# The final expert item's down projection in plain fp32, with its tables and the residual rows moved

### What does this kernel compute?

```python
def swiglu(x, w_g, w_u, w_d):
    return (jax.nn.silu(x @ w_g) * (x @ w_u)) @ w_d
...
    for e in range(N_EXPERTS):
        y = y + combine[..., e:e + 1] * swiglu(x, w_g[e], w_u[e], w_d[e])
...
        x = layer_norm(ALPHA * x + f, p['ln2_g'][l], p['ln2_b'][l])
```

### What does the change do?

The final item's four split pieces of the down projection are multiplied as plain fp32 from the landed weights and the unsplit hidden features (hlast), so ScalarE and VectorE split nothing for them. The tables about the final item's rows are built by VectorE at the end of item two, and the small matmul with them runs at the start of the final item. The residual rows are made four steps at the end of item one and four at the end of item two. The closing normalization is reordered: ScalarE takes its sums earlier for two tiles and normalizes these two, VectorE does the other two, and each tile waits for its own store.

```diff
             for tt in range(TT):
                 sp.wait_ge(y_added, 2 * tt + 2)
-                sp.dma_start(xd[tt * P:(tt + 1) * P], X[:, tt, :]).then_inc(z_stored, 16)
-            for tt in (3, 0, 1, 2):
-                if tt == 3:
-                    sp.wait_ge(out_pool, 1)
+                sp.dma_start(xd[tt * P:(tt + 1) * P], X[:, tt, :]).then_inc(z_stored[tt], 16)
+            for tt in (0, 1, 3, 2):
+                if tt >= 2:
+                    sp.wait_ge(out_pool, TT - tt)
...
+            def hidden_whole(b):
+
+                act.wait_ge(h_tr, final * N_BLK + (b + 1))
+                n = blk(b)
+                nc.scalar.activation(hlast[:, 2 * b:2 * b + n, :],
+                                     bank[B_HT[b % 2]][:, 0:n * CAP].rearrange("p (a n) -> p a n", a=n),
+                                     ACT.Copy).then_inc(ht_hi, 1)
+
+            def moments(tt):
+
+                x = X[:, tt, :]
+                act.wait_ge(y_added, 2 * tt + 2)
+                if tt > 0:
+                    act.wait_ge(sum_done, 2 * tt)
+                nc.scalar.activation(junk, x, ACT.Copy, accum_out=mom[:, tt, 0:1]).then_inc(sum_done, 1)
+                act.wait_ge(sum_done, 2 * tt + 1)
+                nc.scalar.activation(mom[:, tt, 1:2], mom[:, tt, 0:1], ACT.Copy, scale=-1.0 / D).then_inc(mean_done, 1)
+                act.wait_ge(mean_done, tt + 1)
+                nc.scalar.activation(junk, x, ACT.Square, bias=mom[:, tt, 1:2],
+                                     accum_out=mom[:, tt, 2:3]).then_inc(sum_done, 1)
...
                 if p % 2 == 0 and 2 <= p < 10:
-                    hidden_high(p // 2 - 1, final)
-                e_split(p + ESPL, final)
+                    hidden_whole(p // 2 - 1)
+                if p + ESPL <= N_SPLIT_LAST:
+                    e_split(p + ESPL, final)
...
+                if p == 9:
+                    moments(0)
+            hidden_whole(4)
+            moments(1)
+            hidden_whole(5)
...
-            def item(j, first=False):
+            def item(j, begun=2):
...
                     e_low(p + ESPL, j)
-                    if first and p >= 6:
-                        residual_base(p - 6)
-                if first:
-                    for i in range(5, 8):
+                if begun < 2:
+                    for i in range(4 * begun, 4 * begun + 4):
                         residual_base(i)
-                    last_slots()
+                if begun == 1:
+                    last_tables()
                 e_low(0, j + 1)
...
-                if p % 2 == 0 and 2 <= p < 10:
-                    hidden_low(p // 2 - 1, final)
-                e_low(p + ESPL, final)
+                if p + ESPL <= N_SPLIT_LAST:
+                    e_low(p + ESPL, final)
+                if p == 6:
+                    last_slots()
                 if p >= 5:
                     add_rest(p - 5)
...
             dve.wait_ge(y_added, 2 * TT)
-            spread(0, X[:, TT - 1, :])
+            for i, tt in enumerate((3, 2)):
+                spread(i, X[:, tt, :])
             turn_std(0)
-            dve.wait_ge(z_stored, 16 * TT)
-            scale_rows(0, X[:, TT - 1, :]).then_inc(out_pool, 1)
+            turn_std(1)
             affine_out(0)
-            turn_std(1)
             affine_out(1)
-            turn_std(2)
+            for i, tt in enumerate((3, 2)):
+                dve.wait_ge(z_stored[tt], 16)
+                scale_rows(i, X[:, tt, :]).then_inc(out_pool, 1)
             zs = ybuf[2]
...
-            dve.wait_ge(out_pool, 1)
-            spread(1, zs)
-            affine_out(2)
-            scale_rows(1, zs).then_inc(last_ready, 1)
+            dve.wait_ge(out_pool, 2)
+            spread(2, zs)
+            scale_rows(2, zs).then_inc(last_ready, 1)
...
             pool.wait_ge(rows_free, 1)
+            pool.wait_ge(rt_last, 1)
...
-            pe.wait_ge(rt_last, 1)
-            for tt in range(TT):
-                ins = mm(bank[7][:, 0:4], sel_last[:, tt, :], about[:, tt, :], start=(tt == 0), stop=(tt == TT - 1))
-            ins.then_inc(about_mm, 1)
...
+                    if what == "dn" and not more:
+                        if p in SPLIT:
+                            o = SPLIT.index(p)
+                            raw, (slot, n_in) = raw_slot(o), (in_e[o % ERING], landed(o, j))
...
+                        pe.wait_ge(slot, n_in)
+                        for kk in range(kn):
+                            k = k0 + kk
+                            ins = mm(out, hlast[:, k, :], cols(raw, kk), start=(k == 0), stop=(k == last - 1))
```

More of the change, by code:

```diff
@@ L81 @@
 ERING, ESPL = 6, 4
+N_SPLIT_LAST = 10
 AHEAD = 3
@@ L295, in build_trunk @@
         eh = at("eh", [P, 2, 2 * P], F32)
+        o_ht = here()
         hth = at("hth", [P, F_SPLIT, CAP], F32R)
+        hlast = at("hlast", [P, FET, CAP], F32, o_ht)
         htl = at("htl", [P, F_SPLIT, CAP], F32R)
@@ L307, in build_trunk @@
         ybuf = [rows[:, :], xg32[:, :, :].rearrange("p k n -> p (k n)"), yrows[:, :]]
-        junk = eraw[:, ERING - 1, 0:D]
+        junk = at("junk", [P, D], F32, o + 2 * EW * 4)[:, :]
         bank = [ctx.enter_context(nc.psum_tensor(f"bank{i}", [P, 512], F32)) for i in range(8)]
@@ L368, in build_trunk, with own_std @@
         rt_last, about_mm, rt_slots = sem("rt_last"), sem("about_mm"), sem("rt_slots")
-        y_added, z_stored, base_in = sem("y_added"), sem("z_stored"), sem("base_in")
+        y_added, base_in = sem("y_added"), sem("base_in")
+        z_stored = [sem(f"z_stored{tt}") for tt in range(TT)]
         sum_done, mean_done, out_sd = sem("sum_done"), sem("mean_done"), sem("out_sd")
+        sd_own = sem("sd_own")
         out_rs = sem("out_rs")
         rows_free = sem("rows_free")
+        def own_std(i):
+            return rstd[:, (TT - 1, TT - 2, TT - 1)[i]:(TT, TT - 1, TT)[i]]
         ident = cst[:, C_ID:C_ID + P]
@@ L853, in _ @@
                     nc.scalar.activation(begun[:, :], eps[:, 0:1], ACT.Copy).then_inc(rows_free, 1)
[L854 to L866, removed]
+                if p == 9:
[3 more added lines that the diff above has]
+            hidden_whole(5)
+            for tt in range(2):
                 act.wait_ge(sum_done, 2 * tt + 2)
@@ L869, in _ @@
                                      scale=1.0 / D).then_inc(out_sd, 1)
+            for tt in range(2):
                 act.wait_ge(out_rs, tt + 1)
-                act.wait_ge(z_stored, 16 * TT)
-                nc.scalar.activation(x, x, ACT.Identity, scale=rstd[:, tt:tt + 1],
+                act.wait_ge(z_stored[tt], 16)
+                nc.scalar.activation(X[:, tt, :], X[:, tt, :], ACT.Identity, scale=rstd[:, tt:tt + 1],
                                      bias=nmr[:, tt:tt + 1]).then_inc(out_norm, 1)
[L874 to L878, removed]
+            for i in range(3):
+                act.wait_ge(ln_mv, 3 * TT + i + 1)
+                nc.scalar.activation(own_std(i), mv[:, i, 1:2], ACT.Sqrt, bias=eps[:, 0:1]).then_inc(sd_own, 1)
         @block.vector
@@ L1178, in _ @@
             step(V.tensor_tensor(mixk[:, 1, :], etmp[:, 1, :], mixk[:, 0, :], ALU.mult))
[L1180 to L1191, removed]
@@ L1192, in _, with last_tables @@
-            dve.wait_ge(sel_mm, 2)
-            for tt in range(TT):
-                ins = V.tensor_scalar(sel_last[:, tt, :], slot_no[:, :], place[:, tt:tt + 1], None, ALU.is_equal)
-            ins.then_inc(rt_last, 1)
+            def last_tables():
+                step(V.tensor_scalar(lastb[:, :], end[:, 7:8], float(CAP), -float(CAP), ALU.mult, ALU.add))
+                step(V.tensor_scalar(dist[:, :, :], rowk[:, :, :], lastb[:, 0:1], None, ALU.subtract))
+                V.tensor_tensor(place[:, :], dist[:, 0, :], dist[:, 1, :], ALU.max)
+                step(V.tensor_scalar(inl[:, :, :], dist[:, :, :], 0.0, None, ALU.is_ge))
+                V.tensor_tensor(grow[:, :, :], rowk[:, :, :], inl[:, :, :], ALU.mult)
+                V.tensor_copy(about[:, :, 0], cst[:, C_TOK:C_TOK + TT])
+                V.memset(about[:, :, 2:4], 1.0)
+                step(V.tensor_tensor(wlast[:, :, :], mixk[:, :, :], inl[:, :, :], ALU.mult))
+                V.tensor_tensor(wrest[:, :, :], mixk[:, :, :], wlast[:, :, :], ALU.subtract)
+                V.tensor_tensor(about[:, :, 1], wlast[:, 0, :], wlast[:, 1, :], ALU.add)
+                step(V.tensor_tensor(grow[:, :, :], rowk[:, :, :], grow[:, :, :], ALU.subtract))
+                V.tensor_copy(gidx[:, :, :], grow[:, :, :])
+                for tt in range(TT):
+                    ins = V.tensor_scalar(sel_last[:, tt, :], slot_no[:, :], place[:, tt:tt + 1], None, ALU.is_equal)
+                ins.then_inc(rt_last, 1)
@@ L1235, in last_slots @@
             def last_slots():
+                dve.wait_ge(about_mm, 1)
+                step(V.tensor_copy(mslot[:, :], bank[B_XG[0]][:, 0:4]))
                 tok, valid = mslot[:, 0:1], mslot[:, 2:3]
@@ L1270, in _ @@
             e_low(3, 0)
```

(40 more changed lines are left out.)

### Where does the old version spend its time?

The page is one execution under the profiler, slowest core; times in us unless marked ns, Lnnn a source line. Parts: engine busy times, 40 slices in busy tenths (PEclk is TensorE's granted clock), DMA queues, the critical chain, the costliest instruction groups (busy, mean ns, idle before and its releaser), DMA issues.

```text
span 1643.9 us, 20032 instructions
## 1 busy us (share of the span) xinstructions
PE 1586.4 (97%) x7315; PEld 1266.4 (77%) x7315; DVE 1151.1 (70%) x1339; ACT 807.0 (49%) x1095; POOL 171.1 (10%) x112
## 2 busy tenths in 40 slices
PE   8999999999999999999999999799999999999994
PEld 7877777888888888878777778577777777777772
DVE  6888846584434333288888674799788898888886
ACT  5344442252322222253444422657777777777763
POOL 0410005142000000004100051110000000000030
PEclk9999999999999999999999999899999999999997
DMA  5222222325454233222312235199999999999994
GB/s 211 77 93 74 77 102 90 103 74 203 146 198 147 103 119 99 98 69 77 103 65 77 78 116 205 75 341 377 388 375 367 374 372 388 372 364 372 372 394 158
DMA packets 133521, 324.52 MB, mean 197 GB/s; under 512 B 8188, under 2 KB 19836, under 8 KB 132944
## 3 DMA queue, kind: packets, MB, share of 16 engines
q1 hardware_dynamic: 124432, 290.27, 49.4%
q0 software_dynamic: 5872, 21.84, 3.4%
q10 hardware_dynamic: 3152, 11.54, 1.8%
HBM read 297.06 MB, written 27.26 MB: 197 GB/s over the span
## 4 chain that ended last, share of the span: by engine, by line
PE 91%; DVE 3%; DMA 2%; ACT 2%; issue 1%; SPq 0%; POOL 0%; DVEq 0%; ACTq 0%; POOLq 0%
PE bank L1475 15%; PE bank L1476 15%; PE bank L1477 15%; PE bank L1760 8%; PE bank L1762 8%; PE bank L1761 8%; PE bank L1514 4%; PE bank L1515 4%; PE bank L1513 4%; PE bank L1768 3%; PE bank L1739 1%; PE bank L1587 1%; PE bank L1600 1%; PE bank L1572 1%; DMA eraw<-expert_dn 1%
## 5 line engine op out<-in xcount | busy, mean ns | idle before, releaser
L890 DVE TENSOR_TENSOR wlo<-raw,whi 128x1024 fp32r<-128x1024 f32 x170 | 239.1, 1409 | 206.7 <-ACT whi L563 206.3
L1475 PE MATMUL bank<-xth,whi 128*128 128x512 f32 (+1 forms) x976 | 381.4, 391 | 1.7 <-DVE wlo L890 1.7
L1476 PE MATMUL bank<-xtl,whi 128*128 128x512 f32 (+1 forms) x976 | 370.6, 380 | 0.0
L1477 PE MATMUL bank<-xth,wlo 128*128 128x512 f32 (+1 forms) x976 | 370.4, 380 | 0.0
L1115 DVE TENSOR_TENSOR ewlo<-eraw,ewhi 128x2048 fp32r<-128x2048 f32 x132 | 302.1, 2290 | 67.1 <-ACT ewhi L759 66.0
L759 ACT ACTIVATE ewhi<-eraw 128x2048 fp32r<-128x2048 f32 x132 | 252.2, 1911 | 50.9 <-PE bank L1762 46.8
L563 ACT ACTIVATE whi<-raw 128x1024 fp32r<-128x1024 f32 x170 | 178.5, 1051 | 137.0 <-PE bank L1515 123.9
L1475 PEld LDWEIGHTS bank<-xth,whi 128*128 128x128 f32 x976 | 184.0, 188 | 50.6 <-issue 8.5
L1476 PEld LDWEIGHTS bank<-xtl,whi 128*128 128x128 f32 x976 | 184.1, 189 | 36.8 <-issue 3.8
L1477 PEld LDWEIGHTS bank<-xth,wlo 128*128 128x128 f32 x976 | 183.8, 188 | 35.3
L1760 PE MATMUL bank<-ewhi,xgh 128*128 128x512 f32 (+1 forms) x440 | 170.0, 386 | 2.9 <-DVE xgl L1201 2.9
(11 more groups left out here) (292 smaller groups left out, 2388.9 us busy)
## 6 DMA issues: line engine op xcount, KB each, us to landing
eraw<-expert_gu SPq DMA_DIRECT2D x121, 1024.0 KB, 8.9
raw<-dense_w SPq DMA_DIRECT2D x170, 512.0 KB, 3.5
eraw<-expert_dn SPq DMA_DIRECT2D x44, 1024.0 KB, 10.9
eplain<-expert_dn SPq DMA_DIRECT2D x22, 768.0 KB, 12.4
item_rows<-zero POOLq DMA_DIRECT2D x8, 1024.0 KB, 4.9
rows<-item_rows ACTq DMA_DIRECT2D x10, 512.0 KB, 6.4
item_results<-yrows ACTq DMA_DIRECT2D x10, 512.0 KB, 6.6
lngb<-lnrow SPq DMA_DIRECT2D x3, 1024.0 KB, 5.8
```

The lines of the kernel that those rows point to most:

```text
L890: V.tensor_tensor(wlo[:, g % SPL, :], raw[:, g % RAW, :], whi[:, g % SPL, :], ALU.subtract).then_inc(lo_done, 1)
L1475: mm(out, wh, xh, start=first, stop=False)
L1476: mm(out, wh, xl, start=False, stop=False)
L1477: return mm(out, wl, xh, start=False, stop=last)
```

### What were the times without the change?

| what | value |
|---|---|
| time, median of 3 runs | 1645.86 us (1643.87 to 1646.38) |
| the profiled execution's own time | 1645.74 us |
| its span | 1643.9 us |
| TensorE busy, share of the span | 1586.4 us, 97% |
| VectorE busy | 1151.1 us, 70% |
| ScalarE busy | 807.0 us, 49% |
| chain that ended last: TensorE, VectorE, DMA, ScalarE | 91%, 3%, 2%, 2% |

### What did the forecast say?

It took TensorE's waits for hidden rows to bound the first items, and VectorE, with additions paced by gathers, the end. Routing 0, first items 3 and final item 4 sum to 7 us, so 1639 us, range 1634 to 1643.5.

### What happened to the run time?

About level: a run takes 0.41% less time than it did.

The changed kernel takes 1638.82 us as the median of 5 runs (1635.54 to 1640.16), beside 1645.73 us for the kernel before (5 runs, 1643.21 to 1646.38). The ratio is 0.9959 with a 95% interval of 0.9945 to 0.9974: 6.9 us less, between 4.3 and 9.1.

What follows compares the result with a forecast made beforehand.

Steps and rivals of the forecast that it cites:

- 3 us in the first items: First two items: moving the eight residual steps to the item ends removes TensorE's waits for hidden rows; net about 3 us.
- 4 us at the end: Final item and closing normalization: earlier residual additions and a shorter closing together gain about 4 us.
- later reloads of the weight ring: After the ends of items one and two: later ring reloads may give back some gain; no size given.
- room for 4.9 and 7.6 us more of VectorE's work: Ends of items one and two: moved work takes 4.9 and 7.6 us, nearly fitting beside TensorE's about 17 us queue.
- the tables bring nothing: Routing ahead of item one: tables and small matmul lie in waiting or idle time, so removing them gains 0.
- the residual additions would end about 2 us earlier: Final item: VectorE loses four splits of 2.28 us, so additions end about 2 us earlier, still paced by gathers.
- A closing 2 to 3 us shorter: After the last residual addition: VectorE had 23 us; the new order has some 20 to 21 us.
- TensorE is not last: Final item: TensorE's last matmul ends at 1620.6 us, while VectorE works on to 1636.07 us.
- The projection in plain fp32 is longer: Final item's down projection: plain fp32 costs TensorE about 3 us more for the 16 steps that change.
- The way to a slower kernel: Final item: TensorE idles, its clock falls, the projection runs there, ending some 15 us later: about 1651 us; slower 0.05.

### Why was the prediction right, and where it missed?

The forecast was 1639 us out of 3 us in the first items and 4 us at the end; measured were 1638.82 us, 6.9 us less than the kernel before. The main cause was among its steps, with the smaller of the two shares. That the sum came out within 0.2 us is in part luck, as two of its terms missed in opposite directions.

- **Main cause.** In the kernel before VectorE made the eight residual steps (1.22 us each) between the splits of item one, and TensorE waited 3.73 us in all for the hidden rows behind them. With the steps moved to the ends of items one and two these waits are gone. Shown by three runs: with the residual rows alone put back into item one, the changed kernel went from 1638.82 to 1642.88 us and the three waits returned at 1.26, 1.84 and 0.64 us; with almost all of their work left out of the kernel before, it took 1641.06 us beside 1645.02 us; and with the move alone made to the kernel before it took 1637.99 us beside 1645.37 us.
- **A net gain of about 3 us in the first items was too small.** It is 4.1 us by putting the rows back. The forecast took something off for later reloads of the weight ring. They gave nothing back in item two, which became 0.7 us shorter (49.1 us, not 49.84), and in item three at most 0.4 us (49.5 us in three of the profiles, 49.1 in the others). What the forecast left out is the reload of the closing's gain and bias (1 MB), which follows the last residual step. Before, it is issued at 1116.0 us, ahead of item two's weights; ScalarE waits 1.08 us for one of these and TensorE 0.49 us for the hidden rows behind it. After, it is issued at 1158.5 us, and both waits are gone from item two. The 0.4 us in item three appear where it is issued at 1160.2 to 1161.7 us, with two such waits of ScalarE of 0.62 to 0.73 us. The ends of the two items had room for 4.9 and 7.6 us more of VectorE's work, as forecast.
- **That the tables bring nothing held as far as it can be told.** With them put back ahead of item one the kernel took 1639.81 us, with an interval that covers the changed kernel's; the first matmul still waited for the low half of the gathered rows. One reading was off without consequence: in the kernel before, the small matmul about the last rows ran just ahead of TensorE's 2.86 us of idling, from 1063.50 to 1064.55 us, and not inside them.
- **That the residual additions would end about 2 us earlier was the step that failed.** They end 48.35 to 48.49 us behind the last unsplit piece ahead of the final item in the three profiles with the change's final item whole, and 48.53 to 49.25 us in the three with the old one: 0 to 0.9 us earlier. The prediction named the gathers as the pace and still counted the freed VectorE time as a gain. VectorE did finish earlier, and then waited for the next row: 7.2 us in all in the changed kernel, the longest 3.21 us, beside 0.8 us before. The slot steps of 1.3 us, which the change moved into the final item, do not explain the shortfall: with the tables and these steps put back ahead of and in item one, VectorE waited 10.8 us for gathered rows, and the additions took 49.38 us. With the projection split again VectorE was the later side once more: it waited 0.23 us, and the additions took 50.15 us.
- **A closing 2 to 3 us shorter was near, and at the low end.** It takes 20.9 us in every profile with the new order and 22.2 to 23.2 us in those with the old: 1.3 to 2.3 us. With the old order put back the kernel took 1640.03 us, 1.2 us more. How much it is depends on when the last store to DRAM lands, for which the old order waits.
- **"TensorE is not last" held.** The projection in plain fp32 is longer: a step takes 0.86 us, against 0.68 us for three matmuls of a split one at the same clock, which makes 2.9 us for 16 steps, with about 3 us forecast. Its last matmul ends about 4.4 us before VectorE first needs it.

Terms as measured: about 4 us for the residual rows, 1.3 to 2.3 us for the closing, 0 to 0.9 us for the additions. That is 5.3 to 7.2 us, and the times say 6.9 us with an interval from 4.3 to 9.1.

The way to a slower kernel that the prediction feared, a wait of TensorE that lowers its clock for the longer projection, did start. TensorE waited once for the hidden rows of the final item, 3.21 us where it had been 2.00 us (two later waits of 0.96 and 1.25 us are gone), and the clock fell behind it. This is the changed kernel's table of windows (length, busy time of each engine with instructions, granted clock, DMA share, GB/s):

```profile
core 0: us, PE busy (x) PEld busy (x) DVE busy (x) ACT busy (x) POOL busy (x), PEclk, DMA share, GB/s
1587.00:1596.00 9.00, 7.30 (x40) 6.51 (x41) 4.85 (x7) 3.10 (x7) 2.81 (x3) 0.81 1.04 393
1596.00:1614.90 18.90, 18.90 (x48) 8.34 (x46) 14.21 (x22) 7.95 (x17) 1.87 (x2) 1.00 0.60 230
```

The granted clock was 0.81 over the 9 us with the wait, and 1.00 again over the whole of the down projection. So the projection never ran at the lower level.

### What carries over to other kernels?

Work that nobody needs soon, put between an engine's urgent steps, is paid by whoever waits for those steps; look for the point of the loop where the consumer has most work queued, and put it there. Before counting freed engine time as gain, ask what the next step of that engine waits for: if it is a transfer, the gain ends there. And when the parts of a change are worth a tenth of a per cent or two, the profile's own execution can differ from the median by as much as a part: cut every profile at the same marks and compare stretches whose code is the same, to see how far they scatter.

### What did the runs show of the hardware?

**The clock ahead of the first item differs from execution to execution.** Eight kernels were profiled: the one before, the changed one, and six variants of the two. In the routing, which sorts the rows by expert ahead of item one, TensorE is idle again and again, and the first piece of item one starts at the lower of the clock's two levels (1.2 and 2.4 GHz): its matmuls follow each other at 0.43 us instead of 0.23 us. In six of the eight profiles 11 to 13 matmuls ran at the lower level, in two (the changed kernel, and the move alone) only 5. The windows from 1066.5 to 1074 us of the kernel before and then of the changed one:

```profile
1066.50:1074.00 7.50, 6.59 (x18) 5.23 (x19) 7.35 (x5) 2.82 (x2) 6.59 (x4) 0.57 0.90 296
```

```profile
1066.50:1074.00 7.50, 7.50 (x28) 6.08 (x29) 7.50 (x4) 3.16 (x4) 4.25 (x3) 0.82 0.98 313
```

Six matmuls fewer at 0.2 us each are 1.2 us, and in the same two profiles the first item starts earliest of all (1066.38 and 1065.44 us; 1066.83 to 1068.09 us in the others). The routing's code is the same in the kernel before and in that with the move alone, so this is not the change. The earlier start has the same origin. Before the routing, 16 transposes begin at the same time behind the same wait, and take 3.63 us before and 1.97 us after; the granted clock from 1038.7 to 1042.3 us is 0.53 and 1.00:

```profile
1038.73 3.63 PE L1468 MATMUL bank<-cst,X 128*128 128x128 f32 x16 [2.04 <-DVE X L954]
```

```profile
1038.78 1.97 PE L1495 MATMUL bank<-cst,X 128*128 128x128 f32 x16 [2.04 <-DVE X L977]
```

Executions of one kernel differ too: the changed kernel's five have a mean granted clock of 0.988 to 0.990, and the profiled one, the shortest, has the 0.990. The earlier start (1.0 us) and the six matmuls are together about 2.2 us of the 10.2 us between the two spans.

**A gather's issue on GpSimd is held up by a split on VectorE.** Issuing one of the gathers takes 0.94 us alone, and up to 3.08 us beside a split. GpSimd's timeline of the kernel before:

```profile
1589.46 3.07 POOL L1435 DMA_INDIRECT rows<-item_results,gidx  x1 [3.65 <-DVE X L1286]
1593.19 0.94 POOL L1435 DMA_INDIRECT xg<-item_results,gidx  x1 [0.66 <-DVE X L1286]
1597.38 3.08 POOL L1435 DMA_INDIRECT yrows<-item_results,gidx  x1 [3.25 <-DVE X L1286]
```

And VectorE's, of the same kernel:

```profile
1589.44 2.28 DVE L1115 TENSOR_TENSOR ewlo<-eraw,ewhi 128x2048 fp32r<-128x2048 f32 x1
...
1593.62 2.28 DVE L1115 TENSOR_TENSOR ewx<-eraw,ewx 128x2048 fp32r<-128x2048 f32 x1
...
1597.36 2.28 DVE L1115 TENSOR_TENSOR ewlo<-eraw,ewhi 128x2048 fp32r<-128x2048 f32 x1
```

The two long issues begin 0.02 us after a split of 2.28 us has begun, and take 2.13 us longer; the short one begins 0.43 us before a split and is not held up. The first three gathers of that kernel begin 0.33, 0.46 and 0.57 us into a split and take 2.82, 2.64 and 2.54 us. Whenever they begin, all five long issues end 0.81 to 0.86 us after the split has ended. The Trainium skill, page "SBUF — State Buffer", section "SBUF: two separate sides", says that VectorE with two inputs in SBUF and a GpSimd operation that reads SBUF lock each other out of a shared pair of ports for a whole instruction, and that whichever starts first holds it. The trace agrees: a split reads two tensors in SBUF, and the 2.13 us are nearly its 2.28 us. In the changed kernel, where the final item has four splits fewer, each of the last four gathers of the residual additions takes 0.94 us to issue; before, one of the last four took 3.08 us. What that is worth was not tried by itself: the next gather waits for a free buffer first. The fourth gather is still held up in the changed kernel (2.74 us, begun 0.35 us into a split), and it is for its rows that VectorE waits longest in the additions, 3.21 us.
